# One matmul of each feed-forward down unit is issued as two matmuls over parts of its 512 columns

## The chip, the cores and the metric

The kernel runs on one core of a Trainium2 chip. The metric is the device time of one execution in microseconds (us). The kernel before was timed three times: 1650.32, 1651.29 and 1652.37 us, median 1651.29 us. Times are given in us unless ns is written.

## The reference, cut to what matters

The reference runs two layers of a first kind and two of a second kind over 256 tokens of width 1024, in float32, and ends with a norm. Each layer of the first kind holds two feed-forward parts, so the whole program has four of them (`f` = 0 to 3), and the change touches only these:

```
x = x + 0.5 * swiglu(rms_norm(x, ffn1_norm[l]), ffn1_w1[l], ffn1_w3[l], ffn1_w2[l])
...
def swiglu(h, w1, w3, w2):
    return (jax.nn.silu(h @ w1) * (h @ w3)) @ w2        # D_MODEL = 1024, D_FF = 2816
```

The last product, `(...) @ w2`, is the "down" product: 2816 hidden features into 1024 columns, for 256 tokens.

## The kernel before

Precision. A float32 product is made of three products in the type float32r, a float32 of fewer mantissa bits. Each operand is kept as a high and a low part (`whi`, `wlo` for weights, the two parts of `Y` for hidden values, `hT_hi` and `hT_lo` for the normed input). `passes` gives the three pairs high·high, high·low and low·high, and all of them add up in PSUM. Some smaller products elsewhere (attention, norms, transposes) are done in plain float32 instead.

Ring. Weights come from HBM in units of 128x2048 through a ring of three slots. SyncE issues the load, ScalarE (`act_high`, L426) makes `whi`, VectorE (`dve_low`, L437) makes `wlo` and raises `lo_ready`, and TensorE raises `unit_used` when it has done with a unit, for which ScalarE waits before it writes `whi` of the slot again.

A feed-forward part. 2816 hidden features are 11 pairs of 128 (`FF_PAIRS`). Each pair takes three units: two "up" units (w1 and w3; `up_unit`, matmuls on L505, 48 matmuls of 256 moving columns each) and one "down" unit (w2; `down_unit`, matmuls on L552). A down unit calls `down_piece` four times, for two token tiles `t` and two halves of the output's 1024 columns. Each call makes six matmuls: two row blocks `mt` of the unit by three passes `k`. In each of them the stationary operand is a 128x128 block of the hidden values and the moving operand is 512 columns of `whi` or `wlo`. So a down unit is 24 matmuls of 512 columns, and each adds into a whole PSUM bank. Four banks hold the sums through all 11 pairs of the part.

Order. TensorE runs its program in order. The first down unit of a part and the pairs 2 to 9 (a loop with two pairs in its body, four turns) go through `down_unit`; the last two down units are issued in eight pieces by `pe_last_down` (`dn.0` to `dn.7`), between transposes of the next stage. After `dn.4`, `dn.5`, `dn.6` and `dn.7` VectorE adds a bank to `x` (L686, `dve_add`), and the next stage starts from there: transposes (L335), high and low parts (L349, L356).

Each matmul of the program shows in the trace as a weight load (LDWEIGHTS, engine PEld) and a matmul (MATMUL, engine PE); a plain float32 product shows as two such pairs, a transpose as one. Plain float32 products that the prediction uses: L1057 (256 moving columns), L2219 (`idle_products`, 128 columns), L2231 (64 columns), L2259 (one column), L2211 (64 columns, with 15 stationary columns instead of 128). Float32r products that it uses: L1120 (512 and 384 moving columns), L1177 (256 moving columns, stationary operand from `Y`), L1016 and L2192 (96 and 32 stationary columns).

Of the kernel before, what the change touches and what calls it, by code (L numbers as in the profile page):

```python
# [21 lines left out]
T = 256  # L22
# [10 lines left out]
FF_PAIRS = D_FF // 256  # L33
FFN_UNITS = 3 * FF_PAIRS
FF_LOOP = (FF_PAIRS - 3) // 2


GRID_W, NA_HEADS, NA_WIN_R, NA_WIN_C, HD = 64, 8, 8, 16, 64
# [88 lines left out]
def passes(left, right):  # L127

    return (left[0], right[0]), (left[0], right[1]), (left[1], right[0])
# [314 lines left out]
class FFN:  # L444
# [16 lines left out]
    def sp(self, sp, l, w1, w3, w2, early=None, late=None, start=None):  # L461
# [15 lines left out]
        if early:  # L477
            early()
        with sp.Fori(0, FF_LOOP) as i:
            base = sp.snap(i * 6 + (u0 + 5), min_val=u0 + 5, max_val=u0 + FFN_UNITS)  # L480
# [13 lines left out]
    def pe(self, pe, norm):  # L494
# [22 lines left out]
        def down_unit(u, slot, par, j1, start=False):  # L517
            pe.wait_ge(s.lo_ready, u + 1)
            pe.wait_ge(s.hid_ready, FF_PAIRS * f + j1)
            if start:  # L520
                pe.wait_ge(s.scale_ready, f + 1)
            for t in range(NT):
                for half in range(2):
                    mm = self.down_piece(pe, slot, par, t, half, start)
            mm.then_inc(s.unit_used, 1)
# [10 lines left out]
        down_unit(u0 + 4, (u0 + 4) % RING, 0, 1, start=True)  # L536
        with pe.Fori(0, FF_LOOP) as i:
            for h in range(2):
# [8 lines left out]
    def down_piece(self, pe, slot, par, t, half, start=False, stop=False):  # L547
        for mt in range(2):
            h = [self.hid(par, part)[:, mt, t * P:(t + 1) * P] for part in range(2)]
            w = self.ring.w(slot, mt * D + half * 512, 512)  # L550
            for k, (a, b) in enumerate(passes(h, w)):
                mm = pe.matmul(self.m["B"][self.acc[t][half]][:, :], a, b, start=(start and mt == 0 and k == 0),  # L552
                               stop=(stop and mt == 1 and k == 2))
        return mm

    def pe_last_down(self, pe, k):
# [11 lines left out]
    def act(self, act):  # L568
# [14 lines left out]
        def triple(t, last=False):  # L583
            u = u0 + 2 + 3 * t
            r.act_high(act, u + 2)
            silu(u, (t + 1) % 2, t + 1)
            r.act_high(act, u + 3)
            if last:
                return
            r.act_high(act, u + 4)  # L590
            self.act_hidden(act, (t + 1) % 2, t + 1, u if t >= 1 else None)

        triple(0)
        with act.Fori(0, FF_LOOP) as i:
            for h in range(2):
# [23 lines left out]
    def dve(self, dve):  # L619
# [24 lines left out]
        def triple(t, last=False):  # L644
            u = u0 + 2 + 3 * t
            r.dve_low(dve, u + 2)
            scaled(u, (t + 1) % 2, t + 1)
            r.dve_low(dve, u + 3)
            gate(u + 1, (t + 1) % 2, t + 1)
            if last:  # L650
                return
            r.dve_low(dve, u + 4)
            self.dve_hidden(dve, (t + 1) % 2, t + 1)

        triple(0)
        with dve.Fori(0, FF_LOOP) as i:
            for h in range(2):
# [2191 lines left out]
```

## Time and profile before

| | before |
|---|---|
| median of 3 runs | 1651.29 us |
| profiled execution, device time | 1653.51 us |
| its span, first to last instruction | 1651.7 us |
| TensorE (PE) busy | 1604.6 us, 97% |
| PE weight loads busy | 1453.4 us |
| VectorE busy | 1069.4 us, 65% |
| ScalarE busy | 825.6 us, 50% |
| matmuls | 11196 |

"Busy" of PE is a share of the span in which at least one matmul is under way. Matmuls are pipelined, so the duration of one (389 ns for 512 columns) is more than what it costs; what it costs is the distance from its start to the start of the next. A row "x24" in a chain or a timeline merges 24 instructions, and a distance is read from the starts of two rows and the count between them.

### The profile page before, as it was taken

The numbers are of one execution on the slowest core, as the hardware profiler recorded it, in microseconds if no ns is written. First come the engines' busy times: TensorE is split into PE (matmuls) and PEld (weight loads), VectorE is DVE, ScalarE is ACT, GpSimd is POOL, SyncE is SP. The second block draws the span as 40 slices with busy tenths as digits, with TensorE's granted clock in tenths as the row PEclk, the third lists the DMA queues.
The fourth block names the chain that finished last, engine by engine and source line by source line (L and its number), as shares of the span: only waits on it lengthen the run. The fifth ranks groups of instructions, "written<-read, shape, count | busy, mean of one in ns | idle before, by whom it ended". The sixth has DMA issues, their size and how long they took to land.

```text
span 1651.7 us, 27196 instructions
## 1 busy us (share of the span) xinstructions
PE 1604.6 (97%) x11196; PEld 1453.4 (88%) x11196; DVE 1069.4 (65%) x1269; ACT 825.6 (50%) x1123; POOL 257.7 (16%) x208
## 2 busy tenths in 40 slices
PE   7999999999999999999999999999999999999997
PEld 7999888888989999899988888898999898879885
DVE  4555557665855555655565767576555589968995
ACT  5443446653454343543444665345343475756563
POOL 0000060010000000000025001000000059405940
PEclk9999999999999999999999999999999999999999
DMA  7657555333455656555745534354655465146612
GB/s 229 223 180 226 174 185 176 125 128 100 164 171 189 194 179 197 159 197 189 228 160 179 169 111 141 103 197 139 210 180 193 133 222 187 33 135 206 203 33 89
DMA packets 206612, 273.97 MB, mean 166 GB/s; under 512 B 18774, under 2 KB 167096, under 8 KB 206008
## 3 DMA queue, kind: packets, MB, share of 16 engines
q1 hardware_dynamic: 206376, 272.67, 51.5%
q8 instruction: 66, 1.08, 0.3%
q14 instruction: 26, 0.21, 0.0%
q10 hardware_dynamic: 144, 0.00, 0.0%
HBM read 271.61 MB, written 1.08 MB: 165 GB/s over the span
## 4 chain that ended last, share of the span: by engine, by line
PE 84%; DVE 11%; ACT 2%; issue 2%; POOL 1%; DMA 0%; SPq 0%; POOLq 0%; ACTq 0%; DVEq 0%
PE bank L505 30%; PE bank L552 14%; PE bank L987 8%; PE bank L976 7%; PE bank L1177 4%; PE bank L2039 3%; DVE wlo L437 2%; PE bank L2295 2%; PE bank L1259 2%; PE bank L2017 2%; PE bank L1120 1%; PE bank L2192 1%; PE bank L1095 1%; DVE hT_lo L356 1%; PE bank L2065 1%
## 5 line engine op out<-in xcount | busy, mean ns | idle before, releaser
L437 DVE TENSOR_TENSOR wlo<-raw,whi 128x2048 fp32r<-128x2048 f32 (+2 forms) x258 | 584.5, 2269 | 328.9 <-ACT whi L426 328.0
L426 ACT ACTIVATE whi<-raw 128x2048 fp32r<-128x2048 f32 (+2 forms) x258 | 484.4, 1880 | 310.5 <-PE bank L552 100.9
L505 PE MATMUL bank<-hT_hi,whi 128*128 128x256 f32 x1408 | 398.0, 283 | 1.0 <-DVE wlo L437 0.5
L505 PE MATMUL bank<-hT_lo,whi 128*128 128x256 f32 x1408 | 396.8, 282 | 0.0
L505 PE MATMUL bank<-hT_hi,wlo 128*128 128x256 f32 x1408 | 396.5, 282 | 0.0
L505 PEld LDWEIGHTS bank<-hT_hi,wlo 128*128 128x128 f32 x1408 | 270.8, 192 | 0.0
L505 PEld LDWEIGHTS bank<-hT_hi,whi 128*128 128x128 f32 x1408 | 266.1, 189 | 3.7 <-DVE wlo L437 1.1
L505 PEld LDWEIGHTS bank<-hT_lo,whi 128*128 128x128 f32 x1408 | 266.6, 189 | 1.4
L552 PE MATMUL bank<-whi,Y 128*128 128x512 f32 x704 | 223.6, 389 | 0.0
L310 POOL TENSOR_TENSOR st<-st 128x1 f32<-128x1 f32 x18 | 17.6, 979 | 939.1 <-ACT X L303 939.1
L552 PEld LDWEIGHTS bank<-whi,Y 128*128 128x128 f32 x704 | 132.1, 188 | 25.9
L552 PE MATMUL bank<-wlo,Y 128*128 128x512 f32 x352 | 137.0, 389 | 0.0
L987 PE MATMUL bank<-hT_hi,whi 128*128 128x256 f32 x448 | 126.7, 283 | 1.8 <-DVE X L1701 1.8
L987 PE MATMUL bank<-hT_lo,whi 128*128 128x256 f32 x448 | 124.3, 278 | 0.0
L987 PE MATMUL bank<-hT_hi,wlo 128*128 128x256 f32 x448 | 124.3, 277 | 0.0
L574 ACT ACTIVATE X<-X 128x512 f32<-128x512 f32 x44 | 27.8, 632 | 173.7 <-DVE X L630 173.6
L987 PEld LDWEIGHTS bank<-hT_hi,whi 128*128 128x128 f32 x448 | 84.2, 188 | 5.2 <-DVE X L1701 2.6
L987 PEld LDWEIGHTS bank<-hT_hi,wlo 128*128 128x128 f32 x448 | 84.4, 188 | 0.0
L987 PEld LDWEIGHTS bank<-hT_lo,whi 128*128 128x128 f32 x448 | 84.2, 188 | 0.1
L2039 PE MATMUL bank<-hT_hi,whi 128*128 128x256 f32 x288 | 80.3, 279 | 0.5 <-ACT G L2446 0.5
L2039 PE MATMUL bank<-hT_lo,whi 128*128 128x256 f32 x288 | 79.5, 276 | 0.0
L2039 PE MATMUL bank<-hT_hi,wlo 128*128 128x256 f32 x288 | 79.5, 276 | 0.0
(398 smaller groups left out, 2836.1 us busy)
## 6 DMA issues: line engine op xcount, KB each, us to landing
raw<-in_ffn_w SPq DMA_DIRECT2D x132, 1024.0 KB, 5.5
raw<-in_w_in SPq DMA_DIRECT2D x80, 1024.0 KB, 5.5
raw<-in_w_out SPq DMA_DIRECT2D x16, 1024.0 KB, 4.9
raw<-in_w_br_na SPq DMA_DIRECT2D x4, 1024.0 KB, 5.4
raw<-in_w_br_mla SPq DMA_DIRECT2D x4, 1024.0 KB, 5.1
raw<-in_w_br_gla SPq DMA_DIRECT2D x4, 1024.0 KB, 5.0
raw<-in_cmp_k_w SPq DMA_DIRECT2D x4, 1024.0 KB, 6.0
raw<-in_cmp_v_w SPq DMA_DIRECT2D x4, 1024.0 KB, 5.2
```

The costliest lines, as they stand in the source:

```text
L426: act.activation(m["whi"][:, slot, 0:w], m["raw"][:, slot, 0:w], ACT.Copy).then_inc(s.hi_ready, 1)
L437: dve.tensor_tensor(m["wlo"][:, slot, 0:w], m["raw"][:, slot, 0:w], m["whi"][:, slot, 0:w].bitcast(F32), ALU.subtract).then_inc(s.lo_ready, 1)
L505: mm = pe.matmul(B[bank][:, mt * T:(mt + 1) * T], a, b, start=(n == 0 and k == 0), stop=(n == KK - 1 and k == 2))
L552: mm = pe.matmul(self.m["B"][self.acc[t][half]][:, :], a, b, start=(start and mt == 0 and k == 0), stop=(stop and mt == 1 and k == 2))
L574: act.activation(self.sil(par), self.sil(par), ACT.Silu, scale=2.0).then_inc(s.silu_ready, 1)
L976: mm = pe.matmul(B[bank + t][:, :], a, b, start=(h == 0 and k4 == 0 and k == 0), stop=(h == 1 and k4 == 3 and k == 2))
L987: mm = pe.matmul(B[bank][:, mt * T:(mt + 1) * T], a, b, start=(kk == 0 and k == 0), stop=(kk == KK - 1 and k == 2))
L1177: mm = pe.matmul(bank[:, m2 * T:(m2 + 1) * T], a, b, start=(kk == 0 and k == 0), stop=(kk == 3 and k == 2))
L1259: mm = pe.matmul(B[2 + 2 * t + half][:, :], a, b, start=(h == 0 and k2 == 0 and k == 0), stop=(h == 3 and k2 == 1 and k == 2))
L2017: mm = pe.matmul(B[TOK_BANK[i][t]][:, :], a, b, start=(h == 0 and k4 == 0 and k == 0), stop=(h == 1 and k4 == 3 and k == 2))
L2039: mm = pe.matmul(B[bank][:, mt * T:(mt + 1) * T], a, b, start=(n == 0 and k == 0), stop=(n == KK - 1 and k == 2))
L2295: mm = pe.matmul(B[OUT_BANK[2 * t + half]][:, :], a, b, start=(first and k2 == 0 and k == 0), stop=(last and k2 == 1 and k == 2))
```

## The change

The matmul `t = 1, half = 1, mt = 1, k = 2` is the last of the 24 of each down unit. It is issued as two matmuls on the same stationary operand, over the first `cut` columns of the bank and over the rest. `cut` depends on the feed-forward part: 256, 384, 128 and 448, so the two pieces have 256+256, 384+128, 128+384 and 448+64 columns. The flag `stop` is set on the second piece only. `down_piece` returns the second piece, so the semaphore of the unit is raised by it. Nothing else is changed; `down_piece` is called from `down_unit` and from `pe_last_down`, so all 11 down units of each part have it.

```diff
+DOWN_CUT = (256, 384, 128, 448)
...
             for k, (a, b) in enumerate(passes(h, w)):
-                mm = pe.matmul(self.m["B"][self.acc[t][half]][:, :], a, b, start=(start and mt == 0 and k == 0),
-                               stop=(stop and mt == 1 and k == 2))
+                cut = DOWN_CUT[self.f] if (t, half, mt, k) == (1, 1, 1, 2) else 0
+                for c, n in ((0, cut), (cut, 2 * T - cut)) if cut else ((0, 2 * T),):
+                    mm = pe.matmul(self.m["B"][self.acc[t][half]][:, c:c + n], a, b[:, c:c + n],
+                                   start=(start and mt == 0 and k == 0),
+                                   stop=(stop and mt == 1 and k == 2 and c + n == 2 * T))
         return mm
```

## Rows read from the trace of the kernel before

**Rows 1.** The page: span, busy time of PE, granted clock in 40 slices.
```profile
span 1651.7 us, 27196 instructions
PE 1604.6 (97%) x11196; PEld 1453.4 (88%) x11196; DVE 1069.4 (65%) x1269; ACT 825.6 (50%) x1123; POOL 257.7 (16%) x208
...
PEclk9999999999999999999999999999999999999999
```

**Rows 2.** Busy time in four stretches, one inside each feed-forward part.
```profile
core 0: us, PE busy (x) PEld busy (x) DVE busy (x) ACT busy (x) POOL busy (x), PEclk, DMA share, GB/s
37.00:188.00 151.00, 151.00 (x1085) 142.56 (x1084) 81.42 (x55) 63.01 (x46) 0.00 (x0) 1.00 0.68 215
500.00:651.00 151.00, 151.00 (x1083) 142.49 (x1081) 81.82 (x56) 61.20 (x45) 0.00 (x0) 1.00 0.59 191
689.00:840.00 151.00, 151.00 (x1083) 142.35 (x1082) 81.93 (x56) 63.10 (x47) 0.00 (x0) 1.00 0.66 211
1151.00:1302.00 151.00, 151.00 (x1084) 142.56 (x1083) 81.68 (x55) 61.48 (x46) 0.00 (x0) 1.00 0.58 186
```

**Rows 3.** Chain that ended last, 100 to 125 us: start us, us, what.
```profile
104.65 5.44 PE bank L552 x24
110.09 11.31 PE bank L505 x96
121.39 3.63 PE bank L552 x16
```

**Rows 4.** Same chain, end of the fourth part, 1300 to 1320 us.
```profile
1302.30 9.53 PE bank L552 x42
...
1311.86 0.75 DVE x L686
1312.61 0.66 DVE X L316
1313.27 0.71 DVE x L686
```

**Rows 5.** Timeline, PE, end of the second part: start us, us, instruction, idle before.
```profile
662.12 0.39 PE L552 MATMUL bank<-whi,Y 128*128 128x512 f32 x1
664.01 1.16 PE L335 MATMUL bank<-consts,x 128*128 128x128 f32 x8 [1.50 <-DVE x L686]
```

**Rows 6.** Line L552, all instructions: duration ns min/median/max, forms.
```profile
L552 PE MATMUL bank<-whi,Y x704: 387/389/478, 37.5 to 1312.8; 128*128 128x512 f32 x176
L552 PEld LDWEIGHTS bank<-wlo,Y x352: 187/188/193, 37.5 to 1312.3; 128*128 128x128 f32 x176
```

**Rows 7.** Timeline, PE: first and last of the 23 matmuls of 384 columns.
```profile
331.94 0.33 PE L1120 MATMUL bank<-wlo,Y 128*128 128x384 f32 x1
...
335.77 0.34 PE L1120 MATMUL bank<-whi,Y 128*128 128x384 f32 x1
```

**Rows 8.** Timeline, PE: first and last of 25 matmuls of 256 columns.
```profile
383.04 0.40 PE L1177 MATMUL bank<-Y,whi 128*128 128x256 f32 x2
...
385.91 0.28 PE L1177 MATMUL bank<-Y,whi 128*128 128x256 f32 x1
```

**Rows 9.** Weight loads of 96 and 32 columns (float32r), 128 (plain): duration ns.
```profile
L1016 PEld LDWEIGHTS bank<-hT_hi,whi x16: 161/161/162, 247.5 to 901.4; 128*96 128x96 f32 x16
...
L2192 PEld LDWEIGHTS bank<-whi,Y x128: 106/108/108, 1354.5 to 1551.9; 128*32 128x32 f32 x128
...
L2231 PEld LDWEIGHTS bank<-KEEP,X x32: 186/192/192, 1406.8 to 1575.6; 128*128 128x128 f32 x32
```

**Rows 10.** Timeline, PE: plain float32, short moving operands, 128 stationary columns.
```profile
1403.58 1.50 PE L2219 MATMUL bank<-consts 128*128 128x128 f32 x12
...
1406.80 2.00 PE L2231 MATMUL bank<-KEEP,X 128*128 128x64 f32 x16
1408.61 0.94 PE L2111 MATMUL bank<-mask_r,ident_r 128*128 128x512 f32 x3
...
1442.87 1.05 PE L2259 MATMUL bank<-consts,G 128*128 128x1 f32 x8
1443.79 0.42 PE L2151 MATMUL bank<-consts,X 128*128 128x128 f32 x2
```

**Rows 11.** Timeline, PE: plain float32, 64 moving columns, 15 stationary columns.
```profile
1400.13 0.63 PE L2211 MATMUL bank<-par,KEEP 128*15 128x64 f32 x16 [0.40 <-ACT KEEP L2437]
1400.69 0.66 PE L2162 MATMUL bank<-X 128*64 128x256 f32 x4
```

**Rows 12.** Timeline, PE: plain float32, 256 moving columns.
```profile
367.46 1.99 PE L1057 MATMUL bank<-X 128*128 128x256 f32 x8
369.38 1.13 PE L1062 MATMUL bank<-X 64*128 64x256 f32 x8
```

**Rows 13.** Timeline, all engines, end of a down unit in the first part.
```profile
59.46 0.39 PE L552 MATMUL bank<-whi,Y 128*128 128x512 f32 x1
59.46 0.19 PEld L505 LDWEIGHTS bank<-hT_hi,whi 128*128 128x128 f32 x1
59.69 0.28 PE L505 MATMUL bank<-hT_hi,whi 128*128 128x256 f32 x1
...
59.88 1.92 ACT L426 ACTIVATE whi<-raw 128x2048 fp32r<-128x2048 f32 x1 [3.01 <-PE bank L552]
```

## The prediction

> **What bounds the kernel now.** I read the page first: PE is busy 97% of a span of 1651.7 us, at full granted clock (every slice shows 9 tenths or more) [rows 1]. A share over the whole span says little about the feed-forward parts, so the table of stretches comes next. Inside each of the four parts PE is busy 151.00 of 151.00 us, at clock 1.00 (2.4 GHz), while VectorE has some 82 us of work and ScalarE some 63 [rows 2]. Then the chain that ended last: in these stretches it is PE alone, down units and up units back to back [rows 3]. So every nanosecond that a down unit takes longer moves all that follows. The last view is the end of a part, where PE does wait: the last down matmul is followed by VectorE's add (L686), and PE idles 1.50 us for it [rows 4, 5]. That idle time is no cushion: the add waits for the last matmul of the unit, so its delay is handed on whole.
>
> What one matmul costs is the distance between starts, not its duration. A down unit of 24 matmuls takes 5.44 us, 226.7 ns for 512 columns; 96 up matmuls take 11.30 us, 117.7 ns for 256 columns [rows 3]. A matmul of 384 columns costs 174 ns: 22 distances in 3.83 us [rows 7]. A matmul of 256 columns with the stationary operand in `Y`, as in a down unit, costs 120 ns: 24 distances in 2.87 us [rows 8]. From 384 to 512 columns the step is 53 ns for 128 columns, 0.41 ns a column, and 226.7 - 512 x 0.4167 leaves some 13 ns that do not depend on the columns.
>
> **The change part by part.** L552 has 1056 matmuls (704 + 352) [rows 6], 24 a unit, so 44 down units; each gets one matmul and one weight load more, and no other work. No DMA, no wait and no step of another engine is moved. The columns streamed stay the same, 512 a matmul. What is new is the fixed part of one more matmul, and that a short matmul may no longer cover the weight load that runs beside it.
>
> The weight load decides the price, so it is worked out first. Loads in float32r take 108 ns with 32 stationary columns, 161 with 96, 188 with 128 [rows 6, 9]: 80 ns for 96 columns more, 0.83 ns a column, so 128 columns take 107 ns of loading and the rest is latency. The load of a matmul starts when the matmul before it starts (59.46 for both, then the next start at 59.69) [rows 13]. Hence two neighbouring starts should be at least about 107 ns apart, however few columns are streamed. Plain float32 loads show just that floor: twelve matmuls of 128 columns are (1.50 - 0.275)/11 = 111 ns apart, with 0.275 us the duration of one; sixteen of 64 columns 1.81/16 = 113 ns; eight of a single column 0.92/8 = 115 ns [rows 10]. With 15 stationary columns instead of 128, matmuls of 64 columns come every 0.56/16 = 35 ns [rows 11]. So the floor comes with the stationary columns, not with the moving ones or with issue. I take 112 ns for each piece under 256 columns.
>
> The sums, per down unit against 226.7 ns, times 11 units:
> - Part 0, 256+256: 2 x 120 = 240 ns, +13 ns; +0.15 us.
> - Part 1, 384+128: 174 + 112 = 286 ns, +59 ns; +0.65 us.
> - Part 2, 128+384: the same two in the other order, +59 ns; +0.65 us. Before the short piece stands a matmul of 512 columns and after the long one a load of the up unit, both covered as now.
> - Part 3, 448+64: 226.7 - 64 x 0.4167 = 200 ns for 448 columns (between the 384 and 512 rows), + 112 = 312 ns, +85 ns; +0.94 us.
>
> Together +2.4 us. No row shows a float32r matmul under 256 columns, so the short pieces are bounded from both sides. Below: no floor, only the 13 ns of one more matmul, 44 x 13 = +0.6 us. A gain is excluded: the streamed columns are the same and every distance seen has a positive fixed part. Above: the short piece runs as a plain float32 product does. There 256 columns take two records of 240 ns (1.92 us for eight) [rows 12], 480 ns against 120, four times the float32r price. For 128 columns the float32 product takes 2 x 111 = 223 ns and for 64 columns 2 x 113 = 226 ns [rows 10]. That makes 174 + 223 - 227 = +170 ns in parts 1 and 2 (22 units, 3.7 us), 200 + 226 - 227 = +199 ns in part 3 (2.2 us), and with part 0 +6.1 us. If the slow piece stays a single record at a quarter of the rate, 128 columns take the 227 ns of 512 and 64 columns the 120 ns of 256: +174 ns in parts 1 and 2 (3.8 us), 200 + 120 - 227 = +93 ns in part 3 (1.0 us), with part 0 +5.0 us. I take the floor, because it is measured in the same array with loads of nearly the same duration (192 ns for a plain float32 load of 128 columns, 188 ns for a float32r one) [rows 6, 9], while the factor of four belongs to products that visibly make two passes in the trace.
>
> The row gives 0.83 ns for each stationary column. The Trainium skill, page "TensorE: Matmul & The Clock Gate", section "LDWEIGHTS (loading the stationary operand)", states columns divided by 1.2, in ns, which is 107 ns for 128; by that rule the floor and the sum are as above, and the trace agrees.
>
> What else hangs on the unit's end: `unit_used` is raised 13 to 85 ns later. ScalarE waits for it to write the next `whi` (3.01 us of idle ended by L552) [rows 13] and VectorE follows. The up unit that reads that slot also starts later by the same amount, and PE has no idle time inside the parts that a late weight would lengthen [rows 2], so this costs nothing. If that cover were gone, it would cost PE at most the same delay again, 2.4 us.
>
> **The rivals.**
> 1. Slower than a measurement's reach: a float32r matmul under 256 columns is streamed four times slower. Place: the short pieces of parts 1, 2 and 3, none in part 0. Price +5.0 us (1656.3), or +6.1 us if it also loads twice. It decides from the point at which the piece is under 256 columns. For it: plain float32 has that rate on the same array [rows 12], and the trace has no narrow float32r matmul to contradict it. Against it: nothing in the rows ties the float32r rate to the width; 512, 384 and 256 lie on one line.
> 2. No floor: the second piece uses the same stationary operand and its load is skipped or hidden, so that only 13 ns stay. +0.6 us, 1651.9. Against it: every matmul in the trace has a load of its own (11196 and 11196) [rows 1], and a one-column matmul still took 115 ns [rows 10].
> 3. A lower floor. If a distance at a short piece lay midway between the 35 ns of the narrow loads and the 112 ns, at some 75 to 80 ns [rows 10, 11], each short piece would cost 35 ns less: 33 x 35 = 1.2 us, so +1.2 us and 1652.5. The same page of the Trainium skill, section "Back-to-back issue gap", states about 81 ns a matmul at 128 columns, loads included; that rule speaks against my floor, and no distance with 128 stationary columns in the rows above is that short.
> 4. The added time is absorbed: then no change. Against it are the 151.00 of 151.00 us [rows 2].
>
> **How the numbers follow.** The profiled execution has a span of 1651.7 us and a device time of 1653.51 us, so 1.8 us lie around the span; it ran 2.2 us above the median of the three timed runs (1651.29). The sum is a difference and is laid on that median: 1651.29 + 2.4 = 1653.7 us, +0.14%. Profiled, I expect a span near 1654.1.
>
> Chances: floor 0.51; rival 1 0.34; rival 2 0.06; rival 3 0.05; rival 4 and the rest 0.04. A measurement of this kernel can tell about 0.2% (3.3 us) from no change; the three runs of before span 2.05 us. The floor case lies within 0.2%, though the runs' scatter of about 1 us takes 0.05 of it above; rival 1 lies above; the others are within, but for 0.02 below. So slower 0.38, same 0.60, faster 0.02. The range has to take in rival 1 with its dearer form (1657.4) and, below, the scatter of rivals 2 and 3: 1651.4 to 1657.4. The likeliest case alone is 1652.7 to 1654.7.
>
> **What would show each step right or wrong.** L552 should show 1100 matmuls, of which 1012 have 512 columns, 22 have 256 columns, 22 each 384 and 128 and 11 each 448 and 64. The distance from the start of a short piece to the next start decides: 112 ns says floor, 210 to 230 says rival 1, 66 or less (128 columns) or 40 (64 columns) says rival 2. A down unit should last 5.45 us in part 0, 5.50 in parts 1 and 2 and 5.53 in part 3; by rival 1 it is 5.61 in parts 1 and 2. Part 2 against part 1 shows whether the order matters; by all rivals it does not. The prediction is wrong if PE shows idle time inside the parts or if a part grows by more than its 11 units do.

## The result and the profile after

The changed kernel takes 1638.26 us (median of four runs, 1637.98 to 1639.53) against 1651.70 us before (four runs, 1650.32 to 1652.37). The ratio is 0.9921, with a 95% interval of 0.9910 to 0.9933: faster by 13.4 us, where 2.4 us slower was forecast and a gain was excluded. The profiled execution took 1639.53 us.

The page of after, to be read against [rows 1]: span, PE, granted clock.
```profile
span 1637.6 us, 27284 instructions
...
PE 1591.2 (97%) x11240; PEld 1441.4 (88%) x11240; DVE 1066.5 (65%) x1269; ACT 825.7 (50%) x1123; POOL 258.3 (16%) x208
...
PEclk9999999999999999999999999999999999999999
```
There are 44 matmuls more, as the change says, and the busy time of PE is 13.4 us shorter. So the time did not come out of idle stretches but out of the matmuls themselves. In the stretch from 37 to 188 us PE is again busy 151.00 of 151.00 us. The granted clock is 1.00 there in both kernels, so a change of clock does not explain it. Over the whole span it is 0.995 before and 0.998 after.

The chain that ended last answers [rows 3]. In after, L506 is the up matmul (L505 before) and L555 the down matmul (L552 before).
```profile
103.27 5.46 PE bank L555 x25
108.73 10.90 PE bank L506 x96
```
The down unit has its 25 matmuls in 5.46 us (5.44 before, 5.45 forecast). The surprise is the row below it: the same 96 up matmuls, untouched by the diff, take 10.90 us and not 11.31. The other parts of after show the same:
```profile
502.19 10.95 PE bank L506 x96
...
688.38 10.90 PE bank L506 x96
699.28 5.51 PE bank L555 x25
...
1164.22 10.98 PE bank L506 x96
```
A turn of down unit and two up units is shorter by 0.39 us in part 0, 0.34 in parts 1 and 2 and 0.31 in part 3. Each part has nine turns with a full run of 96, so that is 9 x (0.39 + 0.34 + 0.34 + 0.31) = 12.4 of the 14.1 us between the two spans. That is also what the medians bear: their interval is a gain of 11.1 to 14.9 us. The other 1.7 us are a difference between two single executions whose clock fell in different short stretches outside these turns: before, it was 0.91 on average from 460 to 480 and from 1120 to 1140 us and 0.83 from 1480 to 1500 us; after, it was 0.93 from 1600 us to the end. They are not put down to the change.

What the split itself costs is seen where the last down matmul ends. Timeline of after: start us, us, instruction; "x2" is the two pieces merged, and for part 1 the weight loads (PEld) are shown too. Part 0, part 1, part 3:
```profile
59.25 0.40 PE L555 MATMUL bank<-whi,Y 128*128 128x256 f32 x2
59.49 0.29 PE L506 MATMUL bank<-hT_hi,whi 128*128 128x256 f32 x1
...
501.80 0.39 PE L555 MATMUL bank<-whi,Y 128*128 128x384 f32 x2
501.97 0.19 PEld L506 LDWEIGHTS bank<-hT_hi,whi 128*128 128x128 f32 x1
502.03 0.33 PE L506 MATMUL bank<-hT_hi,whi 128*128 128x256 f32 x1
502.08 0.19 PEld L506 LDWEIGHTS bank<-hT_lo,whi 128*128 128x128 f32 x1
502.20 0.28 PE L506 MATMUL bank<-hT_lo,whi 128*128 128x256 f32 x1
...
1147.40 0.39 PE L555 MATMUL bank<-whi,Y 128*128 128x448 f32 x2
1147.63 0.37 PE L506 MATMUL bank<-hT_hi,whi 128*128 128x256 f32 x1
1147.83 0.28 PE L506 MATMUL bank<-hT_lo,whi 128*128 128x256 f32 x1
```
The two pieces of part 0 take 0.24 us. In part 1 the two pieces and the first up matmul take 0.40 us, where 0.227 + 0.113 = 0.34 would be without cost: 0.06 us more (0.059 forecast). In part 3 it is 0.43 - 0.34 = 0.09 us (0.085 forecast). In part 2, with the short piece first, the whole price lies inside the unit, 5.51 us against 5.44. The forecast costs are all there. What was not in the sum at all is the 0.41 us that each run of up matmuls gives back.

How one up matmul looks in the two kernels, with the high and low weights as the stationary and the normed input `hT` as the moving operand: a durations view, ns min/median/max, stretch 61 to 70 us. After:
```profile
L506 PE MATMUL bank<-hT_hi,wlo x28: 276/276/276, 60.8 to 69.9; 128*128 128x256 f32 x28
L506 PEld LDWEIGHTS bank<-hT_hi,wlo x27: 187/188/188, 61.0 to 69.8; 128*128 128x128 f32 x27
```
Before:
```profile
L505 PE MATMUL bank<-hT_hi,whi x27: 281/281/281, 60.7 to 69.9; 128*128 128x256 f32 x27
L505 PEld LDWEIGHTS bank<-hT_hi,wlo x26: 192/192/192, 60.9 to 69.7; 128*128 128x128 f32 x26
```
Each matmul of the three passes lasted 5 ns longer before, all of them alike, and the load of one pass in three 4 ns longer (the other two 188 ns in both kernels). The distance was 117.8 ns (11.31/96) instead of some 113.3. The quicker spacing already stood in the trace of before, at L2039: weight products of the second kind of layer, again 256 columns of `hT` against 128 stationary ones. Its page, groups of instructions (count, busy us, mean ns of one):
```profile
L505 PE MATMUL bank<-hT_lo,whi 128*128 128x256 f32 x1408 | 396.8, 282 | 0.0
...
L2039 PE MATMUL bank<-hT_lo,whi 128*128 128x256 f32 x288 | 79.5, 276 | 0.0
```
And its chain, from 1326 us:
```profile
1327.14 27.20 PE bank L2039 x240
```
27.20/240 = 113.3 ns. So two spacings of one form, 4.5 ns apart, are in one program. "Quick" and "slow" below mean these two. The experiments ask what puts a run on the one or the other.

### The profile page after: what moved, and what is told of

The parts are those of the page before. It is cut to its first block, busy times and chain, and to the rows that moved or that the text cites. A ratio compares the mean times of both kernels' runs of the same rounds, so it can differ in the third digit from the quotient of the medians.

```text
span 1637.6 us, 27284 instructions
## 1 busy us (share of the span) xinstructions
PE 1591.2 (97%) x11240; PEld 1441.4 (88%) x11240; DVE 1066.5 (65%) x1269; ACT 825.7 (50%) x1123; POOL 258.3 (16%) x208
## 4 chain that ended last, share of the span: by engine, by line
PE 83%; DVE 11%; ACT 3%; issue 2%; POOL 0%; DMA 0%; SPq 0%; POOLq 0%; ACTq 0%; DVEq 0%
PE bank L506 28%; PE bank L555 14%; PE bank L991 8%; PE bank L980 7%; PE bank L1181 4%; PE bank L2043 3%; DVE wlo L438 3%; PE bank L2299 2%; PE bank L1263 2%; PE bank L2021 2%; PE bank L1124 1%; DVE hT_lo L357 1%; PE bank L1099 1%; ACT whi L427 1%; PE bank L2196 1%
## 5 line engine op out<-in xcount | busy, mean ns | idle before, releaser
L506 PE MATMUL bank<-hT_hi,whi 128*128 128x256 f32 x1408 | 393.0, 279 | 1.2 <-DVE wlo L438 0.5
L506 PE MATMUL bank<-hT_lo,whi 128*128 128x256 f32 x1408 | 390.0, 277 | 0.0
L506 PE MATMUL bank<-hT_hi,wlo 128*128 128x256 f32 x1408 | 389.9, 277 | 0.0
L506 PEld LDWEIGHTS bank<-hT_hi,whi 128*128 128x128 f32 x1408 | 264.9, 188 | 2.8 <-DVE wlo L438 1.6
L506 PEld LDWEIGHTS bank<-hT_lo,whi 128*128 128x128 f32 x1408 | 265.5, 189 | 0.0
L506 PEld LDWEIGHTS bank<-hT_hi,wlo 128*128 128x128 f32 x1408 | 264.7, 188 | 0.0
L555 PE MATMUL bank<-whi,Y 128*128 128x512 f32 (+5 forms) x748 | 224.8, 378 | 0.0
L555 PEld LDWEIGHTS bank<-whi,Y 128*128 128x128 f32 x748 | 140.3, 188 | 27.9
L555 PE MATMUL bank<-wlo,Y 128*128 128x512 f32 x352 | 137.2, 390 | 0.0
L991 PE MATMUL bank<-hT_lo,whi 128*128 128x256 f32 x448 | 125.0, 279 | 0.0
L991 PE MATMUL bank<-hT_hi,wlo 128*128 128x256 f32 x448 | 124.9, 279 | 0.0
L991 PEld LDWEIGHTS bank<-hT_hi,wlo 128*128 128x128 f32 x448 | 84.5, 189 | 0.0
L2782 POOL TENSOR_SCALAR G<-G,par 128x256 f32<-128x256 f32 x60 | 81.2, 1353 | 5.7
L2043 PE MATMUL bank<-hT_lo,whi 128*128 128x256 f32 x288 | 79.5, 276 | 0.0
```

The source lines that it names most:

```text
L506: mm = pe.matmul(B[bank][:, mt * T:(mt + 1) * T], a, b, start=(n == 0 and k == 0), stop=(n == KK - 1 and k == 2))
L555: mm = pe.matmul(self.m["B"][self.acc[t][half]][:, c:c + n], a, b[:, c:c + n], start=(start and mt == 0 and k == 0), stop=(stop and mt == ...
L991: mm = pe.matmul(B[bank][:, mt * T:(mt + 1) * T], a, b, start=(kk == 0 and k == 0), stop=(kk == KK - 1 and k == 2))
L2043: mm = pe.matmul(B[bank][:, mt * T:(mt + 1) * T], a, b, start=(n == 0 and k == 0), stop=(n == KK - 1 and k == 2))
L2782: ins = pool.tensor_scalar((cu, cw)[j % 2][:, 0, :], src, w, None, ALU.mult)
```

## The experiments

The theory I began with: a run of up matmuls holds either spacing from its first matmuls on; an undisturbed sequence of 512-column matmuls leads it to 117.8 ns, and a short matmul just before or inside the run leads it to 113.3. The rivals changed as runs came in: first that the place of the split does not matter, then parity, then the stationary block, then a pair of short matmuls, then the sum of pieces. Chain rows below come from the view of the chain that ended last, 560 to 600 us, if nothing else is said. Lines of `down_piece` and `up_unit` move by one to five with each edit. In every kernel the up matmuls are the row with x96 (or x97).

How far the runs carry. Where one time is given, the kernel was executed once, and 19 executions of before lie between 1649.53 and 1656.28 us. So the readings rest on the rows of the chain and not on totals. Each row comes from one profiled execution, but the nine turns of a part agree, where nothing else is said. In kernels with four different edits each was tried in one part only, so edit and part are not separated there.

**all256: one cut for all parts.**
```diff
+DOWN_CUT = (256, 256, 256, 256)
```


> The cut is 256 in all four feed-forward parts. Theory (the short piece disturbs the even spacing of 512-column matmuls, and the up matmuls behind it fall into a spacing of 113.3 ns instead of 117.8): each of the 36 up runs of 96 that follow a down unit takes about 10.90 us instead of 11.31, and the pieces cost 5 ns more than the one matmul they replace, so 4 x (9 x 0.408 - 0.2) = 13.9 us less than before: about 1637.4 us. Rival (the gain hangs on the size of the piece, the 384+128 and 448+64 cuts among them): parts 1 to 3 go back to 11.31 us a run and the time rises to about 1648.


Measured 1637.61 us (1636.54 to 1642.23) against 1651.29, ratio 0.9918 (0.9902 to 0.9935).
```profile
566.85 10.90 PE bank L506 x96
577.75 5.46 PE bank L555 x25
```
As the theory said: all four parts are quick with 256+256, so the gain does not need the variety of cuts.

**second256: the same cut, at the second of the 24 matmuls.**
```diff
-cut = DOWN_CUT[self.f] if (t, half, mt, k) == (1, 1, 1, 2) else 0
+cut = DOWN_CUT[self.f] if (t, half, mt, k) == (0, 0, 0, 1) else 0
```


> The 256+256 split stands at the second of the 24 matmuls of each down unit, 22 whole matmuls ahead of the up unit. Theory (the spacing of the up matmuls is set by what stands right in front of them): the up runs stay at 117.8 ns, 11.31 us; time about 1651.5 to 1652. Rival (the odd number of matmuls in a unit decides, 25 in place of 24): up runs at 113.5 ns, about 1637.


Measured 1652.37 us (1651.35 to 1657.63), ratio 1.0012 (1.0002 to 1.0023).
```profile
573.39 11.31 PE bank L506 x96
```
The same pieces cost their 1.1 us and give nothing: 22 matmuls of 512 columns stand between them and the run. This is what the forecast described, and it shows that a cut 22 matmuls ahead of the run is not enough.

**half_last: no split, the last down matmul streams half its columns.**
```diff
-                mm = pe.matmul(self.m["B"][self.acc[t][half]][:, :], a, b, start=(start and mt == 0 and k == 0),
+                n = T if (t, half, mt, k) == (1, 1, 1, 2) else 2 * T
+                mm = pe.matmul(self.m["B"][self.acc[t][half]][:, 0:n], a, b[:, 0:n], start=(start and mt == 0 and k == 0),
```


> The last matmul of each down unit has only its first 256 columns; the other 256 columns of that one product are left out, so there are 24 matmuls a unit as before. Theory (a shorter matmul right ahead of the up run is enough): up runs at 113.5 ns, 10.90 us; 0.41 us x 36 = 14.7 us less, and 44 x 0.113 = 5.0 us less for the work left out: about 1632. Rival (an odd number of matmuls, or the same stationary block loaded twice, is what matters): up runs at 117.8 ns, about 1646.5.


Measured 1648.75 us (1647.41 to 1650.67), ratio 0.9982 (0.9972 to 0.9991).
```profile
565.52 5.37 PE bank L553 x24
570.89 11.31 PE bank L505 x96
```
A miss: one short matmul before the run leaves it slow. The 2.5 us come from the down units, 5.37 us instead of 5.44 (44 x 0.07 = 3.1).

**up_split: the second of the 96 up matmuls as 128+128 columns.**
```diff
+                        cuts = ((0, P), (P, T)) if cut and (mt, n, k) == (0, 0, 1) else ((0, T),)
+                        for c, e in cuts:
+                            mm = pe.matmul(B[bank][:, mt * T + c:mt * T + e], a, b[:, c:e], start=(n == 0 and k == 0),
+                                           stop=(n == KK - 1 and k == 2))
```


> Down units as before; the second of the 96 matmuls of each up run is issued as 128+128 columns. Theory (any break of the even spacing works, wherever it stands, for the 256-column matmuls behind it): the rest of the run at 113.3 ns. The split costs about 0.1 us, so some 0.42 - 0.1 = 0.32 us less a run, 40 slow runs (the run behind the scale products is slow too): about 1651.5 - 13 = 1638.5. Rival (it has to be the end of the down unit, for its semaphore or its stationary operand): runs stay at 117.8 ns and 44 x 0.1 = 4.4 us are added: about 1656.


Measured 1640.66 us (1640.12 to 1642.03), ratio 0.9942 (0.9925 to 0.9958).
```profile
567.94 11.02 PE bank L507 x97
```
The down unit is as before and the run is quick, at the price of the cut (0.12 us). So the down unit need not be touched: a cut in the run itself does it.

**Three kernels on parity and pairing.** even_pair splits the last down matmul and leaves out the second, so that 24 remain; odd_single leaves out the second and halves the last, so 23; two_short halves the last two, which have different stationary blocks.
```diff
# even_pair, odd_single
+if (t, half, mt, k) == (0, 0, 0, 1):
+    continue
# two_short
+n = T if (t, half, mt) == (1, 1, 1) and k > 0 else 2 * T
```


> The last matmul of each down unit is split 256+256, and the second of the unit's 24 matmuls is left out, so that a unit has 24 matmuls, an even number. Half_last, with 24 matmuls and one shorter last one, kept the up runs at 117.8 ns; the 256+256 split, with 25, had 113.5. Theory pair (two short matmuls one behind the other move the spacing): up runs at 113.5 ns, about 1637.5 less 44 x 0.227 for the work left out = 1627.5. Rival parity (an odd number in the unit, together with a break): up runs at 117.8 ns, about 1642.

> The second matmul of each down unit is left out and the last one has only 256 of its 512 columns (the rest of that product is left out): 23 matmuls a unit, an odd number, one of them short. Theory pair: up runs stay at 117.8 ns, about 1648.8 - 10 = 1639. Rival parity: up runs at 113.5 ns, about 1624.

> 24 matmuls a down unit; the last two of them, on different stationary blocks, have only their first 256 columns (the other columns of these two products are left out). Theory pair: up runs at 113.5 ns, about 1651.5 - 10 - 15 = 1627. Rival same stationary block (the block loaded twice in a row is what helps): up runs at 117.8 ns, about 1643.5. Rival parity: 117.8 ns too.


Measured 1625.95, 1640.18 and 1631.35 us, with before at 1651.08 on the same chip. even_pair:
```profile
563.34 10.90 PE bank L506 x96
```
odd_single:
```profile
567.88 11.31 PE bank L505 x96
```
two_short:
```profile
564.44 10.90 PE bank L505 x96
```
24 matmuls can lead to the quick spacing and 23 to the slow one, so it is not parity; and two_short shows that the two short matmuls need not share a stationary block. A pair of short matmuls was the reading left, until the kernel singles.

**pads: no edit of any matmul, only the place of the operands.** `hT_hi` and `hT_lo` sit between two paddings of the SBUF; the first is made 32 elements smaller and the second 32 larger, so they lie 128 bytes lower. In the up runs and at L2039 they are the moving operand.
```diff
-sb("hT_front", [P, 40])
+sb("hT_front", [P, 8])
-sb("hT_back", [P, 24])
+sb("hT_back", [P, 56])
```


> The kernel before with the two parts of the normed input 32 elements (128 bytes) earlier in on-chip memory; nothing else changes. Theory (the spacing of 117.8 ns is a matter of timing between neighbouring matmuls and loads, not of addresses): up runs stay at 117.8 ns, about 1651.5. Rival (the moving operand's reads and the weight loads' reads meet at certain addresses): the up runs take another spacing, and the time moves by up to 15 us.


Measured 1660.62 us, before 1651.08. The up runs stay at 11.31 us, but the L2039 products, quick before, are slow now (chain from 1334 us, then durations from 1340 to 1350 us):
```profile
1334.08 28.26 PE bank L2039 x240
```
```profile
L2039 PE MATMUL bank<-hT_hi,whi x29: 279/279/279, 1339.9 to 1349.8; 128*128 128x256 f32 x29
```
28.26/240 = 117.8 ns against 113.3. So the address of the moving operand takes part, and 128 bytes cost the kernel 9.5 us, in one execution each. The duration alone does not name the spacing: it is 279 and 280 ns here and in the up runs of pads, where before had 281 at the same 11.31 us.

**midrun: the cut inside the run of up matmuls,** at the 14th, 26th and 38th of 96 in parts 0 to 2 (128+128) and at the second in part 3, as 192+64.
```diff
+cuts = ((0, 192 if cut == 4 else P), (192 if cut == 4 else P, T)) if cut and (mt, n, k, cut) in ((0, 4, 1, 1), (1, 0, 1, 2), (1, 4, 1, 3), (0, 0, 1, 4)) else ((0, T),)
...
+            up_unit(u, slot, self.up[par], kk_waits, cut=f + 1)
```


> Down units as before; one matmul of each up run is issued in two pieces: 128+128 at the 14th matmul in part 0, at the 26th in part 1, at the 38th in part 2, and 192+64 at the 2nd in part 3. Theory (two spacings that each hold themselves up, and a pair of short matmuls moves the run from one to the other): within a run the spacing is 117.8 ns ahead of the split and 113.3 ns behind it; slow runs get shorter by 82 x 4.5 - 100 = 0.27 us, 0.22, 0.16 and 0.32 us, ten a part, 9.7 us in all: about 1641.5. Rival (the spacing is fixed for a whole run by how it begins): runs of parts 0 to 2 stay at 117.8 ns and pay 0.1 us each: about 1652 with part 3's gain.


Measured 1646.51 us, before 1651.15. Timeline of part 0, PE alone, around the cut:
```profile
61.17 0.28 PE L507 MATMUL bank<-hT_hi,whi 128*128 128x256 f32 x1
61.29 0.34 PE L507 MATMUL bank<-hT_lo,whi 128*128 128x128 f32 x2
61.47 0.33 PE L507 MATMUL bank<-hT_hi,wlo 128*128 128x256 f32 x1
```
Durations before the cut, then behind it:
```profile
L507 PE MATMUL bank<-hT_hi,whi x5: 281/281/281, 59.8 to 61.2; 128*128 128x256 f32 x5
...
L507 PE MATMUL bank<-hT_hi,whi x21: 276/276/276, 63.0 to 69.8; 128*128 128x256 f32 x21
```
This is the clearest view of the switch. One run, one code, one pair of operands: 281 ns each up to the cut, 276 ns each behind it, for the rest of the run. The run of 97 lasts 11.07 us in part 0, 11.18 in part 2, so a later cut gains less. In part 3 the cut of 192+64 left the nine runs behind down units at 117.8 ns (11.42 us with its cost), though the first run of that part, which starts behind the scale products, was quick with it (11.02 us). A cut is no switch as such.

**singles: the last down matmul with 384, 128, 64 and 448 columns in parts 0 to 3, no second piece.**
```diff
+n = (384, 128, 64, 448)[self.f] if (t, half, mt, k) == (1, 1, 1, 2) else 2 * T
```


> The last matmul of a down unit has only its first 384, 128, 64 and 448 columns in parts 0 to 3; the other columns of that product are left out. Theory pair (one short matmul isn't enough, of whatever width): up runs at 117.8 ns in all four parts; 11 x (54 + 115 + 115 + 27) ns = 3.4 us less for the work left out: about 1648. Rival displacement (what counts is by how much the weight loads are put out of step with the matmuls, which a narrow single piece does most): parts 1 and 2 have 113.5 ns, parts 0 and 3 117.8 ns, and the time falls to about 1641.


Measured 1637.42 us, before 1651.15. Chains from 60, 505, 690 and 1150 us:
```profile
75.85 10.89 PE bank L505 x96
...
517.19 11.36 PE bank L505 x96
...
1162.55 10.90 PE bank L505 x96
```
A miss that ends the pair reading: one matmul of 384 or 448 columns leads to the quick spacing, one of 128 does not (nor one of 256, half_last). Part 2, with 64 columns, was quick too (10.98 us).

**pieces: other cuts,** 320+192, 176+176+160, 496+16 and four times 128.
```diff
+DOWN_CUTS = ((320, 512), (176, 352, 512), (496, 512), (128, 256, 384, 512))
```


> All columns are computed; the last matmul of a down unit is issued as 320+192, 176+176+160, 496+16 and 4 x 128 columns in parts 0 to 3. Theory pair: all four parts at 113.4 to 114.5 ns in the up runs (10.90 to 11.0 us). The price by the load floor of 113 ns a piece: 0.01 + (184 + 113 - 227 = 70 ns) in part 0, 3 x 116 - 227 = 0.12 us in part 1, 220 + 113 - 227 = 0.11 us in part 2, 4 x 113 - 227 = 0.23 us in part 3, so some 5.5 us against 14.7 gained: about 1642. Rival: a part whose pieces don't fit stays at 117.8 ns, each worth 3.7 us; if the 16-column piece is too small to count, part 2 does.


Measured 1653.16 us, before 1651.15. Chains from 60 and 1150 us:
```profile
76.46 11.33 PE bank L506 x96
...
1155.94 11.36 PE bank L506 x96
```
Parts 0, 2 and 3 are slow, only part 1 (three pieces) is quick. In part 0 the first run behind a down unit is quick once under way (276 ns a matmul from 45 to 52 us) and the next ones are slow (281 ns), so the history before the cut counts as well.

There is a sharper sign of that, at a place that no edit stands ahead of. Part 0 begins with 48 up matmuls, then the short products of the scale (L513), then the first run of 96, all before the first down unit. Chain of before, then of pieces:
```profile
20.16 5.73 PE bank L505 x48
25.89 0.44 PE bank L513 x4
26.33 11.31 PE bank L505 x96
```
```profile
20.38 5.92 PE bank L506 x48
26.74 10.89 PE bank L506 x96
```
The matmuls and their operands up to here are the same in both kernels, and yet in pieces the 48 are 0.19 us slower and the 96 are quick. odd_single shows the same pair (5.92 and 10.89 us); in after, all256, second256, half_last and cuts2 this run is at 11.31 us as in before. So the spacing does not follow from the order of matmuls ahead of it alone. Whether this first run changes from one execution of a kernel to the next was not measured. For the nine turns of a part the times speak against it: four executions of after lie within 1.6 us.

**best: all256, with a cut for two other slow runs** (128+128 in the run behind the scale products of each part, and 256+256 at the last L1120 product, which stands ahead of a run of 96 matmuls of the up form at L987).
```diff
+up_unit(u, slot, self.up[par], kk_waits, cut=isinstance(j, int) and j == 1)
...
+cut = T if step == "ukv" and (t, half, kk, k) == (1, 1, 1, 2) else width
```


> The 256+256 split in all four feed-forward parts, and two more places: the second matmul of the up run that follows the scale products as 128+128 (4 runs of 96 at 117.8 ns before), and the last 512-column matmul of the key/value latent projection (L1120) as 256+256, ahead of a run of 96 at 117.8 ns in each layer of the first kind. Theory: 4 x (0.43 - 0.1) + 2 x (0.41 - 0.01) = 2.1 us less than all256, about 1635.5. Rival (these runs are held at 117.8 ns by something else): as all256, 1637.6, or a little more.


Measured 1637.03 us (1636.43 to 1642.79), before 1651.15, ratio 0.9926 (0.9905 to 0.9946): not to be told from all256.
```profile
43.07 11.48 PE bank L508 x96
...
340.62 10.90 PE bank L993 x96
```
The L987 run (L993 here) fell from 11.31 to 10.90 us as meant, but in part 0 the first run behind a down unit went to 11.48 us, where all256 has 10.90. With the earlier cut in place, a later run landed elsewhere.

**narrow: the weight loads made shorter.** 22 of each 24 up matmuls have 96, 64, 112 and 32 stationary columns in parts 0 to 3; no split.
```diff
+rows = P if (n, k) in ((0, 0), (KK - 1, 2)) else (96, 64, 112, 32)[f]
```


> Down units as before, nothing is split. In the up runs 22 of the 24 matmuls of each output tile have a stationary operand of only 96, 64, 112 and 32 columns in parts 0 to 3 (the results of the other rows are left out of these terms). Theory collision (the slow spacing is a recurring delay between the reads of one matmul and the weight load that runs beside it, which at 128 stationary columns takes the whole 107 ns of a 256-column matmul): in parts 0, 1 and 3 the runs have 113.3 ns without any split, part 2 (112 columns, 93 ns of load) is open; about 1651.3 - 3 x 4 = 1639 or less. Rival (the spacing has nothing to do with the loads, but with how the matmul's own stream is read): 117.8 ns in all parts, about 1651.


Measured 1651.05 us, before 1652.04. Chains from 503, 690 and 1150 us:
```profile
504.97 11.41 PE bank L506 x96
...
695.78 11.49 PE bank L506 x96
...
1159.44 10.90 PE bank L506 x96
```
With 32 columns the run is quick without any cut. Narrower stationary blocks shorten the weight load, but they also leave fewer rows of results to write, so this kernel does not separate the two. But 64 columns (11.41/96 = 118.9 ns), 112 (119.7) and 96 (part 0, 11.31 us) stay slow, which I had not expected: with half the columns the distance is still 5 ns above the quick one.

**Other places of the operands.** pads24 and pads56 move them 64 bytes down and up; pads8_all256 is pads with the cut of all256.
```diff
# pads24, pads56; hT_back takes up the difference
-sb("hT_front", [P, 40])
+sb("hT_front", [P, 24])    # or 56
```


> The kernel before with the two parts of the normed input 16 elements (64 bytes) later in on-chip memory; nothing is split. Theory collision (addresses decide where the two streams of reads meet, so an offset can favour one spacing or the other, as 32 elements earlier turned most runs of L987 and L2039 from 113 to 118 ns): the share of runs at 118 ns changes somewhere, in the up runs or in L987 and L2039; 1636 to 1661 us. Rival (the earlier offset was a single bad one): as before, 1651 us, each run with the spacing that it had.

> As the last, with 16 elements (64 bytes) earlier. Theory collision: between 1636 and 1661 us, with another set of runs at 118 ns than before. Rival: 1651 us, nothing moves.

> The 256+256 split in all four parts on top of the offset of 32 elements (128 bytes) earlier, under which nearly all runs, not only those behind down units, had 118 ns (1660.6 us). Theory (two spacings everywhere, and the split moves a run): up runs go to 113.3 ns there too, 36 x 0.41 = 14.7 us less, about 1646. Rival (at this offset only the slow spacing can hold): up runs stay at 117.8 ns, about 1661.


Measured 1667.63, 1672.67 and 1663.62 us, before 1652.04. pads24:
```profile
562.34 11.52 PE bank L505 x96
```
pads8_all256:
```profile
575.19 11.31 PE bank L506 x96
```
At 64 bytes off there is a third spacing, 120.0 ns (11.52/96, and 11.51 us in pads56). At 128 bytes off the up runs of pads8_all256 stay slow, and the cut that gave 13.7 us in all256 gives nothing: 1663.62 with it, 1660.62 without, on different chips. Of the four places tried, that of the kernel before is the quickest without the cut; with it only two were tried, and there too that place is the quicker.

**cuts2: four cuts more,** 192+320, 64+448, 16+496 and 416+96.
```diff
+DOWN_CUT = (192, 64, 16, 416)
```


> The last matmul of each down unit is issued as 192+320, 64+448, 16+496 and 416+96 columns in parts 0 to 3; all columns are computed. Theory (where a run lands depends on the whole shift that the split makes, and not on the order of the pieces, as 384+128 and 128+384 both gave 113.3 ns): 192+320 stays at 117.8 ns as 320+192 did, 64+448 has 113.3 as 448+64 had, 16+496 stays at 117.8 as 496+16 did; 416+96 lies between 384+128 and 448+64 and should have 113.3. Two slow parts at +0.04 and +0.11 us a unit, two fast ones at -0.32: about 1651.5 + 1.6 - 6.4 = 1646.5. Rival (the landing depends on the single pieces and their order, and can't be read from the sum): another pattern, 1638 to 1655.


Measured 1657.24 us, before 1653.31. Chain from 505 us:
```profile
507.23 11.31 PE bank L506 x96
```
All four parts are slow, where about 1646.5 us had been expected. In part 3 the change was quick with 448+64 and this kernel is slow with 416+96. 64+448 (part 2) is slow where 448+64 (part 3) was quick; as the part differs too, the order of the pieces is not shown to be the cause. Of the twelve cuts tried at this place the four of the change and 176+176+160 are quick.

## Why the prediction was wrong

**What bounds the kernel: right.** PE alone, back to back, and the end of a down unit handed on in full. That is also why 0.41 us of each run reached the span almost whole.

**The price of the cut: right, in each part.** 5.46, 5.46, 5.51 and 5.46 us for the rows of 25 (the chain puts the rest of the price of parts 1 and 3 on the first up matmul), and +0.06 and +0.09 us across the end of the unit as worked out above. second256 shows the part 0 price alone: 5.47 us a unit and +1.1 us in all, against 44 x 13 ns = 0.6 us. The floor of some 112 ns held, in a form I had not put. In part 1 the load of the first up matmul starts at 501.97, with the short piece, and the next load at 502.08, 0.11 us later. But the first up matmul itself starts already at 502.03, and it is this one that then takes until 502.20. The sum does not change by that. The sign that I had named does: from the short piece to the next start I wanted 112 ns for the floor and 66 ns or less for rival 2, and it is some 0.06 us. By that sign alone rival 2 would have won; only with the next distance does the added time of 0.06 us come out. All four rivals fall with these rows: no piece was streamed at a quarter of the rate, the added time of parts 1 and 3 is that of the floor and not that of rival 2 or 3, and nothing absorbed it. (In the chances, slower was put at 0.38; its two terms, 0.34 and 0.05, add up to 0.39.)

**The failed step** is the sentence "A gain is excluded: the streamed columns are the same and every distance seen has a positive fixed part." It holds for the added matmul alone. It took the distance of its 96 neighbours, 117.7 ns [rows 3], for a price of the form, when it was one of two values that the trace of before had: 113.3 ns at L2039 and 117.8 at L505, both 256 columns in float32r against 128 stationary ones. I read one of them, and [rows 8] even showed a third figure, 120 ns, without my asking why one form has two prices. The groups of the page, 282 ns at L505 and 276 ns at L2039, would have shown it. The sum then needed a term of its own: 36 full runs in nine turns of four parts, each 0.41 us shorter or not. That is -14.8 us or nothing, against +2.4 us: -12.4 us, where -13.4 us were measured, with an interval of -11.1 to -14.9.

**"No DMA, no wait and no step of another engine is moved": true of the feed-forward parts, and not enough.** PE waits for nothing there, before or after. What changed was the distance between the next matmuls, which no wait in the profile shows. That the cut does it by moving the phase of the weight loads against the matmuls is my reading.

**The chances.** 0.02 for faster rested on that exclusion. Even with the two spacings seen, the sign could not have been derived: of twelve cuts at that place five landed on the quick spacing. A forecast would have needed two cases of both signs, near 1638 and near 1654 us.

**What is shown and what is not.** Shown: two spacings of one form that hold themselves (midrun), both in the trace of before; that a cut next to the run, or inside it, can switch it (all256, up_split) and one 22 matmuls earlier does not (second256); that the address of the moving operand (the pads kernels) and the width of the stationary one (narrow, through the load or through the results) take part; that parity, a shared stationary block or a pair of short matmuls is not the condition. Argued only: why these matmuls are the sensitive ones. At 0.41 ns a column, 256 columns stream in some 107 ns, and by [rows 6, 9] a load of 128 columns takes some 107 ns as well, so stream and load would run side by side without a gap, and both read the SBUF; a clash that costs 5 ns would repeat at each matmul, and 281 against 276 ns for every matmul, with 192 against 188 ns for one load in three, fits that. So would something else that meets each matmul, such as the writing of its results, and no run tells them apart. The Trainium skill, page "TensorE: Matmul & The Clock Gate", section "Step-by-step: what each phase is for", states that a load takes no SBUF read bandwidth from the running matmul; by that a clash of the two is not to be expected. No run here isolates the reads, so neither is settled; what pads shows is that an address matters, by whatever path. Open: what decides where a run lands. Pieces of 384+128, 448+64 and a single 64 are quick, 64+448, 320+192 and a single 128 slow, each in one part, and I found no rule that gives all of them. The first run of part 0, quick in two kernels and slow in others behind the same matmuls, says that such a rule would have to know more than the pieces. Removing the slow spacing for good, by operands in other places than the four tried, was not found either.

## What to carry to other kernels

Before a distance is used as a price, look at the durations and distances of all matmuls of the same form: two sharp values a few ns apart mean that neither is fixed, and a long run of the dearer one is worth a trial of its own (a cut at its start, another address). Where such spacings exist, a small edit beside a long run can gain more than it costs (13.4 us here for a price of 2.4), and an edit that only moves operands can lose as much (9.5 us in pads), so the range needs both ends. A gain of this kind hangs on the addresses and the neighbours and has to be measured again after every edit of either.

## What the runs showed of the hardware

- A float32r matmul of 256 columns against 128 stationary ones is spaced by 113.3, 117.8 or 120 ns, each held through a whole run (10.90, 11.31 and, in pads24, 11.52 us for 96). The durations are 276 ns, then 281 (before) or 279 and 280 (pads), then 281 to 285 ns.
- A cut of one matmul into two can switch the spacing of those that follow in the run: 281 ns before it and 276 ns behind it (midrun).
- 64 or 128 bytes in the place of the normed input, the moving operand of the up runs, cost 9.5 to 20.6 us in 1651 (1660.62 for pads, 1672.67 for pads24, one execution each).
- Float32r kept its full rate down to 64 columns: pieces of 448 and 64 hand over after 0.23 us (1147.40 to 1147.63), as one matmul of 512 does. The price of a short piece is the weight load of the matmul after it: it is the matmul behind the 128-column piece that lasts 0.33 us instead of 0.28 (502.03).
- With 32 stationary columns (part 3) the run was quick, with 64 (part 1) it was slow: 10.90 and 11.41 us for 96 in narrow.
